# Final stage of a decoder step: residual sums of the last six tiles on GpSimd, VectorE gating two tiles ahead

## The chip, the cores and the metric

The kernel runs on one core of a Trainium2 chip. Its metric is the device time of one execution in microseconds (us). The profiler records one execution: every instruction of TensorE (PE, with its weight loads as PEld), VectorE (DVE), ScalarE (ACT) and GpSimd (POOL), the DMA transfers, and SyncE (SP), which only issues transfers here.

## The reference, cut to what matters

The whole kernel is one layer of a decoder step: modulated norms, a mixer of convolution and sparse attention, and a mixture of experts with two experts per token. The change lies behind all that, in the stage that brings the expert outputs back to their tokens:

```python
yb = lax.map(expert_block, (xb, blk_e)).reshape(n_blocks * MOE_BLOCK, D)
y = yb[dest] * sw[:, None]                       # the two experts' rows of a token, weighted
f = jax.ops.segment_sum(y, tok, num_segments=T)  # and added
...
xp = xp + ga2p * f[:n_p]                         # gate and residual sum
xs = xs + ga2s * f[n_p:]
y_prompt = rms_norm(xp, final_g)                 # final norm
y_sample = rms_norm(xs, final_g)
```

There are 1024 prompt rows and 8 sample rows of 1024 float32 each.

## The kernel before, in words

`build` runs the stages one after the other with a barrier between them. The last one, `stage_combine` (tiles named `fin_...`), is the only one that the change touches. It works on `TT` = 9 tiles of rows in the order of `seq`: first the tile of 8 sample rows, then 8 tiles of 128 prompt rows. Here they are counted 0 to 8 in that order. The order on each engine is written out by hand, and semaphores tie the engines together:

- GpSimd issues two gathers for each tile (line 3038): the rows of the two experts, from `s_yb` in HBM into `y1` and `y2`. Every tile has its own buffers, so the 18 issues follow each other without a wait.
- SyncE loads the tile's residual rows `x2` (line 3023), the load of a tile waiting for the gathers of the tile before it. From tile 4 on, a store of the tile four before (line 3013), which waits for its norm, stands behind each load. The remaining stores end the stage.
- ScalarE first builds diagonal matrices of the routing weights (line 3051). Later, for each tile, it squares `x2` with a sum over the row (line 3056) and takes the root (line 3058).
- TensorE multiplies the two gathered tiles by their diagonals and adds them in PSUM, in two halves of 512 columns (line 3071). PSUM holds four tiles (`F`), so tile i waits for the gate of tile i - 4.
- VectorE has two functions. `add(i)` multiplies the PSUM halves by the gate vector into `f1` (line 3099, here called the gate) and adds that to `x2` (line 3103, the add). `norm(i)` takes a reciprocal of the root (line 3112) and multiplies `x2` by it and by the gain of the final norm into one of four output buffers (line 3113, the norm).

VectorE runs `add` one tile ahead of `norm`:

```python
            add(0)
            for t in range(TT):
                if t + 1 < TT:
                    add(t + 1)
                norm(t)
```

so the root of tile t is taken on ScalarE while VectorE gates and adds tile t + 1. `f1` has two buffers.

Of the kernel before, what the change touches and what calls it, by code (L numbers as in the profile page):

```python
# [6 lines left out]
ALU = mybir.AluOpType  # L7
# [7 lines left out]
P = 128  # L15
D = 1024
# [20 lines left out]
TT = NT + 1  # L37
# [17 lines left out]
def rows_of(t):  # L55

    return P if t < NT else NB
# [2906 lines left out]
def stage_combine(nc, a, rt):  # L2964
    with Scope(nc, "fin") as s:
# [10 lines left out]
        x2 = [s.sb(f"x2{i}", [P, D]) for i in range(TT)]  # L2976
        y1 = [s.sb(f"y1{i}", [P, D]) for i in range(TT)]
        y2 = [s.sb(f"y2{i}", [P, D]) for i in range(TT)]
        f1 = [s.sb(f"f1{i}", [P, D]) for i in range(2)]
        junk = s.sb("junk", [P, D])  # L2980
        stat = s.sb("stat", [P, TT, 3])
        NOUT = 4
# [10 lines left out]
        x_in = [s.sem(f"x_in{i}") for i in range(TT)]  # L2993
# [3 lines left out]
        gated = s.sem("gated")  # L2997
        summed = s.sem("summed")
# [3 lines left out]
        vch = s.sem("vch")  # L3002
        out_done = [s.sem(f"out_done{i}") for i in range(NOUT)]
        gain_in = s.sem("gain_in")
        block = s.block()
        seq = [TT - 1] + list(range(TT - 1))

        def store(sp, i):
# [6 lines left out]
        @block.sync  # L3015
        def _(sp):
            sp.dma_start(mods[:, :], a["s_mod"][0:NB, 5 * D:6 * D]).then_inc(const_in, 16)
            sp.dma_start(mod[:, :], a["s_mod"][NB:NB + 1, 5 * D:6 * D].to_broadcast([P, D])).then_inc(const_in, 16)
            for i, t in enumerate(seq):
                n = rows_of(t)  # L3020
                if i:
                    sp.wait_ge(y_in[i - 1], 32)
                sp.dma_start(x2[i][0:n, :], a["s_x2"][t * P:t * P + n, :]).then_inc(x_in[i], 16)
                if i == 0:
                    sp.dma_start(gf[:, :], a["final_g"].to_broadcast([P, D])).then_inc(gain_in, 16)
                if i >= LATE:
                    store(sp, i - LATE)
            for i in range(TT - LATE, TT):
                store(sp, i)
            for k in range(NOUT):  # L3030
                sp.wait_ge(out_done[k], 16 * len(range(k, TT, NOUT)))

        @block.gpsimd
        def _(pool):
            for i, t in enumerate(seq):
                n = rows_of(t)
                for k, dst in enumerate((y1, y2)):
                    pool.indirect_dma_start(dst[i][0:n, :], None, a["s_yb"],  # L3038
                                            bass.IndirectOffsetOnAxis(ap=slot[0:n, k, t:t + 1], axis=0)
                                            ).then_inc(y_in[i], 16)  # L3040

        @block.scalar
        def _(act):
            act.wait_ge(diff_ready, 1)
            act.activation(ex[:, :, :], dl[:, :, :], ACT.Exp).then_inc(exps, 1)
            act.activation(e21[:, :, :], diff[:, :, :], ACT.Exp).then_inc(exps, 1)
            act.wait_ge(wgt_ready, 1)
            for i, t in enumerate(seq):
                n = rows_of(t)
                for k in range(2):  # L3050
                    last = act.activation(diag[0:n, i, k, 0:n], ident[0:n, 0:n], ACT.Copy, scale=rt.wgt[0:n, k, t:t + 1])
                last.then_inc(diag_ready, 1)
            for i, t in enumerate(seq):
                n = rows_of(t)
                act.wait_ge(summed, i + 1)
                act.activation(junk[0:n, :], x2[i][0:n, :], ACT.Square, accum_out=stat[0:n, i, 0:1]).then_inc(ss, 1)  # L3056
                act.wait_ge(ss, i + 1)
                act.activation(stat[0:n, i, 1:2], stat[0:n, i, 0:1], ACT.Sqrt, bias=eps[0:n, :], scale=1.0 / D  # L3058
                               ).then_inc(root, 1)
# [15 lines left out]
        @block.vector  # L3075
        def _(dve):
            step = Chain(dve, vch)
            step(dve.memset(eps[:, :], EPS))
            step(dve.tensor_tensor(dl[:, :, :], rt.L[:, :, 0:NGR], rt.gm[:, :, :].to_broadcast([P, TT, NGR]), ALU.subtract))
            dve.tensor_tensor(diff[:, :, :], rt.m[:, 1], rt.m[:, 0], ALU.subtract).then_inc(diff_ready, 1)  # L3080
            dve.wait_ge(exps, 2)
            w1, w2 = (rt.wgt[:, k, :].rearrange("p (t o) -> p t o", o=1) for k in range(2))
            step(dve.tensor_reduce(pg[:, :, :], ex[:, :, :], AX, ALU.add))
            step(dve.scalar_tensor_tensor(out=pg[:, :, :], in0=e21[:, :, :], scalar=1.0, in1=pg[:, :, :],
                                          op0=ALU.add, op1=ALU.mult))
            step(dve.reciprocal(w1, pg[:, :, :]))
            dve.tensor_tensor(w2, w1, e21[:, :, :], ALU.mult).then_inc(wgt_ready, 1)
            dve.wait_ge(wgt_ready, 1)
            dve.wait_ge(const_in, 32)

            def add(i):
                t = seq[i]
                n = rows_of(t)
                m = (mod if t < NT else mods)[0:n, :]
                f, x = f1[i % 2][0:n, :], x2[i][0:n, :]
                dve.wait_ge(mixed, i + 1)
                for c in range(2):
                    cs = slice(c * 512, (c + 1) * 512)
                    last = dve.tensor_tensor(f[:, cs], F[i % 4][c][0:n, :], m[:, cs], ALU.mult)  # L3099
                last.then_inc(gated, 1)  # L3100
                dve.wait_ge(gated, i + 1)
                dve.wait_ge(x_in[i], 16)
                dve.tensor_tensor(x, x, f, ALU.add).then_inc(summed, 1)  # L3103

            def norm(i):
                n = rows_of(seq[i])
                dve.wait_ge(root, i + 1)
                if i == 0:
                    dve.wait_ge(gain_in, 16)
                if i >= NOUT:  # L3110
                    dve.wait_ge(out_done[i % NOUT], 16 * (i // NOUT))
                step(dve.reciprocal(stat[0:n, i, 2:3], stat[0:n, i, 1:2]))  # L3112
                dve.scalar_tensor_tensor(out=out[i % NOUT][0:n, :], in0=x2[i][0:n, :], scalar=stat[0:n, i, 2:3],  # L3113
                                         in1=gf[0:n, :], op0=ALU.mult, op1=ALU.mult).then_inc(normed, 1)

            add(0)
            for t in range(TT):
                if t + 1 < TT:
                    add(t + 1)
                norm(t)  # L3120


def build(nc, a):
    stage_front(nc, a)
    with Scope(nc, "one") as one:
        tile = FirstTile(one)
        stage_compress(nc, a, tile)
        with Scope(nc, "smi") as s:
            sample = SampleInputs(s)
            stage_prompt_attention(nc, a, sample, tile)  # L3130
            stage_sample_attention(nc, a, sample, tile)
    with Scope(nc, "rou") as s:
        rt = Routes(s)
        with Scope(nc, "wts") as w:
            weights = ExpertWeights(w, a)
            stage_merge_route(nc, a, rt, weights)
            stage_experts(nc, a, weights, rt)
        stage_combine(nc, a, rt)
# [72 lines left out]
```

## Time and profile before

| | us |
|---|---|
| median of 3 runs | 2163.52 |
| lowest, highest | 2159.65, 2164.01 |
| the profiled execution: its time | 2162.8 |
| the profiled execution: its span, first to last instruction | 2161.0 |
| busy in the span: TensorE, VectorE, ScalarE, GpSimd | 1907.8, 1287.3, 1073.4, 225.7 |

All times of instructions below are microseconds from the start of the span. The last stage's first instruction stands at about 2103.5, its last norm ends at 2156.6. The shares of busy time of the whole span say little of this stage, since it is 57 us of 2161; a timeline of the stage, one line per instruction or per run of equal instructions on an engine, says more. In such a line stand the start, the duration, the engine, the line of the kernel, the operation, what it writes and reads, the count, and in brackets how long the engine was idle before it and what ended that.

### The profile page before, as it was taken

Reading aid. Unit: us, or ns where it says so; the run is one execution under the profiler, and the core shown is the slowest. Engines: PE = TensorE matmul, PEld = TensorE weight load, DVE = VectorE, ACT = ScalarE, POOL = GpSimd, SP = SyncE. Lnnn points to the kernel's source line nnn. Section 1 sums busy time; section 2 is a strip of 40 time slices with the busy share of each in tenths; the row PEclk is TensorE's granted clock in tenths of the full one; section 3 lists DMA queues with packets and bytes.
Section 4 is the critical chain, followed back from the end, with each engine's and each line's share of the span. In section 5 each row is a group of like instructions: output and inputs, shape, how many; then the busy total and the mean of one; then the engine's idle time right before and its main releaser. Section 6 shows DMA issues by size and latency. Waiting matters only on the chain. (4 is left out here: it accounts for less than half of the span.)

```text
span 2161.0 us, 27814 instructions
## 1 busy us (share of the span) xinstructions
PE 1907.8 (88%) x9998; PEld 1487.0 (69%) x9998; DVE 1287.3 (60%) x1986; ACT 1073.4 (50%) x1684; POOL 225.7 (10%) x203
## 2 busy tenths in 40 slices
PE   6899995999988999888785999589999999997756
PEld 2799785999975667776332355478888888886642
DVE  1534423544434566677413566599888888885536
ACT  5312112444434577777122121368788887774533
POOL 0100000000001233333010000011000000000002
PEclk9999997999997999999888999699999999999877
DMA  8320126643133354202393522389999999997628
GB/s 295 80 98 34 58 77 234 230 186 128 47 87 126 109 167 135 67 30 50 80 217 142 211 103 83 145 336 421 426 416 418 415 415 412 415 365 272 258 92 324
DMA packets 155223, 443.14 MB, mean 205 GB/s; under 512 B 37306, under 2 KB 82174, under 8 KB 123426
## 3 DMA queue, kind: packets, MB, share of 16 engines
q1 hardware_dynamic: 136148, 341.04, 42.5%
q0 software_dynamic: 13792, 81.90, 11.2%
q10 hardware_dynamic: 5184, 18.88, 2.1%
q8 instruction: 62, 1.02, 0.2%
q14 instruction: 37, 0.30, 0.0%
HBM read 387.27 MB, written 58.70 MB: 206 GB/s over the span
## 5 line engine op out<-in xcount | busy, mean ns | idle before, releaser
L2820 DVE TENSOR_TENSOR moe_lo<-wts_raw,moe_hi 128x2048 fp32r<-128x2048 f32 x216 | 484.6, 2286 | 118.7 <-ACT moe_hi L2717 118.4
L2717 ACT ACTIVATE moe_hi<-wts_raw 128x2048 fp32r<-128x2048 f32 x216 | 402.6, 1915 | 95.7 <-DMA wts_raw<-in_w_gate 45.2
L949 DVE TENSOR_TENSOR cmp_xl<-cmp_bank,cmp_xh 128x512 fp32r<-128x512 f32 (+1 forms) x136 | 82.6, 668 | 120.0 <-ACT cmp_xh L903 119.9
L1419 POOL TENSOR_SCALAR att_prow<-att_prow,att_scale 128x640 f32<-128x640 f32 (+15 forms) x96 | 113.4, 1194 | 371.9 <-DVE att_scale L1554 371.9
L873 PE MATMUL cmp_hp<-cmp_xh,cmp_wh 128*128 128x256 f32 (+2 forms) x512 | 150.5, 294 | 0.0
L873 PE MATMUL cmp_hp<-cmp_xh,cmp_wl 128*128 128x256 f32 (+2 forms) x512 | 146.7, 287 | 0.0
L873 PE MATMUL cmp_hp<-cmp_xl,cmp_wh 128*128 128x256 f32 (+2 forms) x512 | 146.5, 286 | 0.0
L1527 DVE TENSOR_TENSOR att_pl<-att_pT,att_ph 128x512 fp32r<-128x512 f32 (+5 forms) x148 | 101.2, 688 | 72.1 <-ACT att_ph L1453 71.8
L2588 PE MATMUL moe_G<-moe_hi,moe_xh 128*128 128x512 f32 x288 | 116.6, 405 | 28.1 <-issue 25.0
L2022 POOL DMA_INDIRECT rou_xg<-s_h,rou_idx x36 | 50.9, 1414 | 814.8 <-PE moe_XT L2607 506.0
L2628 PE MATMUL moe_Y<-moe_hi,moe_hh 128*128 128x512 f32 x288 | 115.8, 402 | 18.9 <-issue 11.0
L1463 ACT ACTIVATE att_prow<-att_S,att_low 128x640 f32<-128x640 f32 (+15 forms) x192 | 107.5, 560 | 41.3 <-DVE att_low L1542 37.8
L2600 PE MATMUL moe_U<-moe_hi,moe_xh 128*128 128x512 f32 x288 | 115.6, 401 | 0.0
L2589 PE MATMUL moe_G<-moe_hi,moe_xl 128*128 128x512 f32 x288 | 115.2, 400 | 0.0
L2590 PE MATMUL moe_G<-moe_lo,moe_xh 128*128 128x512 f32 x288 | 115.1, 400 | 0.0
L2629 PE MATMUL moe_Y<-moe_hi,moe_hl 128*128 128x512 f32 x288 | 114.8, 398 | 0.0
L2630 PE MATMUL moe_Y<-moe_lo,moe_hh 128*128 128x512 f32 x288 | 114.7, 398 | 0.0
L2602 PE MATMUL moe_U<-moe_lo,moe_xh 128*128 128x512 f32 x288 | 112.4, 390 | 0.0
L2601 PE MATMUL moe_U<-moe_hi,moe_xl 128*128 128x512 f32 x288 | 112.2, 390 | 0.0
L1542 DVE TENSOR_REDUCE att_low<-att_S 128x1 f32<-128x640 f32 (+14 forms) x184 | 98.6, 545 | 16.3 <-PE att_S L1376 15.7
L1453 ACT ACTIVATE att_ph<-att_pT 128x512 fp32r<-128x512 f32 (+5 forms) x148 | 87.5, 594 | 36.4 <-PE att_pT L1345 35.9
L441 PE MATMUL fro_ps<-fro_xh,fro_wh 128*128 128x344 f32 x288 | 93.3, 324 | 9.9 <-DVE fro_xl L565 8.0
(450 smaller groups left out, 4372.2 us busy)
## 6 DMA issues: line engine op xcount, KB each, us to landing
wts_raw<-in_w_gate SPq DMA_DIRECT2D x72, 1024.0 KB, 6.9
wts_raw<-in_w_up SPq DMA_DIRECT2D x72, 1024.0 KB, 7.6
wts_raw<-in_w_down SPq DMA_DIRECT2D x72, 1024.0 KB, 8.4
s_yb<-moe_y ACTq DMA_DIRECT2D x36, 512.0 KB, 7.7
smi_kvs<-in_w_ada SPq DMA_DIRECT2D x8, 2048.0 KB, 8.2
fro_wraw<-in_w_ada SPq DMA_DIRECT2D x4, 2048.0 KB, 12.1
s_yb<-att_zero SPq DMA_DIRECT2D x1, 8192.0 KB, 33.0
fro_wraw<-in_w_in SPq DMA_DIRECT2D x12, 512.0 KB, 5.5
```

Source lines behind the costliest of these rows:

```text
L873: last = pe.matmul(hp[u % 2][:, 0:n], lhs[:, w, :], rhs[:, u % 3, at], start=(r == 0 and t == 0 and m == 0), stop=(r == 1 and t == 7 and m ...
L1419: last = pool.tensor_scalar(row, row, scale[:, grp, h:h + 1], None, ALU.mult)
L2588: pe.matmul(G[:, :], xh[k][:, c, :], wh, start=(c == 0), stop=False)
L2589: pe.matmul(G[:, :], xl[k][:, c, :], wh, start=False, stop=False)
L2590: last = pe.matmul(G[:, :], xh[k][:, c, :], wl, start=False, stop=(c == KT - 1))
L2600: pe.matmul(U[:, :], xh[k][:, c, :], wh, start=(c == 0), stop=False)
L2602: last = pe.matmul(U[:, :], xh[k][:, c, :], wl, start=False, stop=(c == KT - 1))
L2628: pe.matmul(Y[part][:, :], hh[:, c, :], wh, start=(c == 0), stop=False)
L2629: pe.matmul(Y[part][:, :], hl[:, c, :], wh, start=False, stop=False)
L2630: last = pe.matmul(Y[part][:, :], hh[:, c, :], wl, start=False, stop=(c == KD - 1))
L2717: act.activation(hi[p][half][:, :], raw[p][half][:, :], ACT.Copy).then_inc(hi_ready[p], 1)
L2820: dve.tensor_tensor(lo[p][half][:, :], raw[p][half][:, :], hi[p][half][:, :], ALU.subtract).then_inc(lo_ready[p], 1)
```

## The change: what it does

For tiles 0 to 2 (`OWN` = 3) nothing moves to another engine. For tiles 3 to 8 the add is done by GpSimd, behind its 18 gathers, once the gate of the tile is done and its `x2` is there; ScalarE's square then waits for a new semaphore, `added`, in place of `summed`. `f1` has four buffers (`NF`) in place of two, and from tile 7 on the gate waits until GpSimd has added the tile four before. VectorE runs `add`, which for tiles 3 to 8 is the gate alone, two tiles ahead of `norm` in place of one.

```diff
-        f1 = [s.sb(f"f1{i}", [P, D]) for i in range(2)]
+        f1 = [s.sb(f"f1{i}", [P, D]) for i in range(4)]
...
+        added = s.sem("added")
         block = s.block()
+        OWN = 3
+        NF = 4
...
         @block.gpsimd
...
+            for i in range(OWN, TT):
+                n = rows_of(seq[i])
+                x = x2[i][0:n, :]
+                pool.wait_ge(gated, i + 1)
+                pool.wait_ge(x_in[i], 16)
+                pool.tensor_tensor(x, x, f1[i % NF][0:n, :], ALU.add).then_inc(added, 1)
...
         @block.scalar
...
-                act.wait_ge(summed, i + 1)
+                if i < OWN:
+                    act.wait_ge(summed, i + 1)
+                else:
+                    act.wait_ge(added, i + 1 - OWN)
...
         @block.vector
...
-                f, x = f1[i % 2][0:n, :], x2[i][0:n, :]
+                f, x = f1[i % NF][0:n, :], x2[i][0:n, :]
+                if i >= OWN + NF:
+                    dve.wait_ge(added, i + 1 - OWN - NF)
                 dve.wait_ge(mixed, i + 1)
...
                 last.then_inc(gated, 1)
-                dve.wait_ge(gated, i + 1)
-                dve.wait_ge(x_in[i], 16)
-                dve.tensor_tensor(x, x, f, ALU.add).then_inc(summed, 1)
+                if i < OWN:
+                    dve.wait_ge(gated, i + 1)
+                    dve.wait_ge(x_in[i], 16)
+                    dve.tensor_tensor(x, x, f, ALU.add).then_inc(summed, 1)
...
             add(0)
+            add(1)
             for t in range(TT):
-                if t + 1 < TT:
-                    add(t + 1)
+                if t + 2 < TT:
+                    add(t + 2)
                 norm(t)
```

On VectorE, before the change, from the add of tile 1 to the add of tile 3 (`fin_x21` is `x2` of tile 1, `fin_f11` the second buffer of `f1`, `fin_F20` the first half of the third PSUM buffer):

```order
L3103 TENSOR_TENSOR fin_x21<-fin_x21,fin_f11 128x1024
L3112 RECIPROCAL fin_stat<-fin_stat 8x1
L3113 SCALAR_TENSOR_TENSOR fin_out0<-fin_x20,fin_stat,fin_gf 8x1024
L3099 TENSOR_TENSOR fin_f10<-fin_F20,fin_mod 128x512
L3099 TENSOR_TENSOR fin_f10<-fin_F21,fin_mod 128x512
L3103 TENSOR_TENSOR fin_x22<-fin_x22,fin_f10 128x1024
L3112 RECIPROCAL fin_stat<-fin_stat 128x1
L3113 SCALAR_TENSOR_TENSOR fin_out1<-fin_x21,fin_stat,fin_gf 128x1024
L3099 TENSOR_TENSOR fin_f11<-fin_F30,fin_mod 128x512
L3099 TENSOR_TENSOR fin_f11<-fin_F31,fin_mod 128x512
L3103 TENSOR_TENSOR fin_x23<-fin_x23,fin_f11 128x1024
```

and with the change, from the add of tile 1 to the gate of tile 4:

```order
L3118 TENSOR_TENSOR fin_x21<-fin_x21,fin_f11 128x1024
L3113 TENSOR_TENSOR fin_f12<-fin_F20,fin_mod 128x512
L3113 TENSOR_TENSOR fin_f12<-fin_F21,fin_mod 128x512
L3118 TENSOR_TENSOR fin_x22<-fin_x22,fin_f12 128x1024
L3127 RECIPROCAL fin_stat<-fin_stat 8x1
L3128 SCALAR_TENSOR_TENSOR fin_out0<-fin_x20,fin_stat,fin_gf 8x1024
L3113 TENSOR_TENSOR fin_f13<-fin_F30,fin_mod 128x512
L3113 TENSOR_TENSOR fin_f13<-fin_F31,fin_mod 128x512
L3127 RECIPROCAL fin_stat<-fin_stat 128x1
L3128 SCALAR_TENSOR_TENSOR fin_out1<-fin_x21,fin_stat,fin_gf 128x1024
L3113 TENSOR_TENSOR fin_f10<-fin_F00,fin_mod 128x512
L3113 TENSOR_TENSOR fin_f10<-fin_F01,fin_mod 128x512
```

The gate and add of tile 2 now stand ahead of the norm of tile 0, and from tile 3 on a norm follows each gate directly, with no add between.

On GpSimd, with the change, the end of its queue in the stage (`fin_y18` and `fin_y28` are the gathered rows of tile 8):

```order
L3041 DMA fin_y18<-s_yb,rou_slot 128x1024
L3041 DMA fin_y28<-s_yb,rou_slot 128x1024
L3049 TENSOR_TENSOR fin_x23<-fin_x23,fin_f13 128x1024
L3049 TENSOR_TENSOR fin_x24<-fin_x24,fin_f10 128x1024
L3049 TENSOR_TENSOR fin_x25<-fin_x25,fin_f11 128x1024
L3049 TENSOR_TENSOR fin_x26<-fin_x26,fin_f12 128x1024
L3049 TENSOR_TENSOR fin_x27<-fin_x27,fin_f13 128x1024
L3049 TENSOR_TENSOR fin_x28<-fin_x28,fin_f10 128x1024
```

Before the change the queue ended with the gathers; the six adds, tiles 3 to 8, now stand behind the last of them.

## Rows read from the trace of the kernel before

**Rows 1.** Chain of waits, 2090 to 2165 us, shares of the stretch by line.

```profile
by line: issue 18.5%; PE fin_F L3071 17.2%; DVE fin_f L3099 13.0%; DMA fin_y<-s_yb,rou_slot 7.3%; DVE fin_x L3103 6.7%; DVE fin_out L3113 3.6%; ACT fin_junk L3056 1.5%; DVE fin_stat L3112 1.4%; POOL fin_y L3038 1.2%; ACT fin_stat L3058 0.4%
```

**Rows 2.** Timeline of the last stage, VectorE: tiles 5 and 6, and the end.

```profile
2143.33 1.28 DVE L3099 TENSOR_TENSOR fin_f<-fin_F,fin_mod 128x512 f32<-128x512 f32 x2
...
2144.64 1.23 DVE L3103 TENSOR_TENSOR fin_x<-fin_x,fin_f 128x1024 f32<-128x1024 f32 x1
...
2145.78 0.15 DVE L3112 RECIPROCAL fin_stat<-fin_stat 128x1 f32<-128x1 f32 x1
...
2145.97 1.29 DVE L3113 SCALAR_TENSOR_TENSOR fin_out<-fin_x,fin_stat,fin_gf 128x1024 f32<-128x1024 f32 x1
...
2147.18 1.28 DVE L3099 TENSOR_TENSOR fin_f<-fin_F,fin_mod 128x512 f32<-128x512 f32 x2
...
2151.03 1.28 DVE L3099 TENSOR_TENSOR fin_f<-fin_F,fin_mod 128x512 f32<-128x512 f32 x2
...
2152.34 1.23 DVE L3103 TENSOR_TENSOR fin_x<-fin_x,fin_f 128x1024 f32<-128x1024 f32 x1
...
2155.31 1.28 DVE L3113 SCALAR_TENSOR_TENSOR fin_out<-fin_x,fin_stat,fin_gf 128x1024 f32<-128x1024 f32 x1
```

**Rows 3.** The same timeline, ScalarE after the last add.

```profile
2153.60 1.06 ACT L3056 ACTIVATE fin_junk<-fin_x 128x1024 f32<-128x1024 f32 x1 [2.38 <-DVE fin_x L3103]
...
2154.78 0.29 ACT L3058 ACTIVATE fin_stat<-fin_stat,fin_eps 128x1 f32<-128x1 f32 x1
```

**Rows 4.** The same timeline, TensorE and its weight loads.

```profile
2111.13 36.94 PE L3071 MATMUL fin_F<-fin_y,fin_diag 8*8 8x512 f32 x72 [13.08 <-DMA fin_y<-s_yb,rou_slot]
...
2143.62 0.19 PEld L3071 LDWEIGHTS fin_F<-fin_y,fin_diag 128*128 128x128 f32 x1 [0.24 <-issue]
...
2147.06 0.19 PEld L3071 LDWEIGHTS fin_F<-fin_y,fin_diag 128*128 128x128 f32 x1 [0.24 <-issue]
```

**Rows 5.** Busy time by engine of one stretch: start:end, length, engines (instructions), granted clock, DMA.

```profile
core 0: us, PE busy (x) PEld busy (x) DVE busy (x) ACT busy (x) POOL busy (x), PEclk, DMA share, GB/s
...
2124.00:2148.00 24.00, 24.00 (x57) 10.33 (x55) 23.50 (x32) 8.66 (x18) 2.83 (x3) 1.00 0.92 371
```

**Rows 6.** Groups by line and form, GpSimd, whole span: busy us, mean ns | idle before.

```profile
L1419 POOL TENSOR_SCALAR att_prow<-att_prow,att_scale 128x1024 f32<-128x1024 f32 x4 | 11.3, 2844 | 13.3 <-DVE att_scale L1554 13.3
...
L1419 POOL TENSOR_SCALAR att_prow<-att_prow,att_scale 128x8 f32<-128x8 f32 x4 | 1.2, 311 | 117.5 <-DVE att_scale L1554 117.5
```

**Rows 7.** Timeline of the last stage, GpSimd's gather issues and VectorE's adds.

```profile
2119.57 1.21 DVE L3103 TENSOR_TENSOR fin_x<-fin_x,fin_f 8x1024 f32<-8x1024 f32 x1
...
2120.43 1.17 POOL L3038 DMA_INDIRECT fin_y<-s_yb,rou_slot  x1 [0.30 <-issue]
...
2121.90 0.94 POOL L3038 DMA_INDIRECT fin_y<-s_yb,rou_slot  x1 [0.30 <-issue]
...
2125.40 1.23 DVE L3103 TENSOR_TENSOR fin_x<-fin_x,fin_f 128x1024 f32<-128x1024 f32 x1
...
2125.63 1.81 POOL L3038 DMA_INDIRECT fin_y<-s_yb,rou_slot  x1 [0.30 <-issue]
```

**Rows 8.** Timeline, attention stage, 836 to 842 us; last row: line 1523, ns min/median/max.

```profile
836.57 0.16 DVE L1554 TENSOR_TENSOR att_scale<-att_scale,att_z 128x4 f32<-128x4 f32 x1
...
836.82 3.74 POOL L1419 TENSOR_SCALAR att_prow<-att_prow,att_scale 128x640 f32<-128x640 f32 x2 [3.31 <-DVE att_scale L1554]
...
839.35 0.37 ACT L1445 ACTIVATE smi_cw<-att_pT 9x256 f32<-9x256 f32 x1 [2.88 <-PE att_pT L1335]
...
839.76 0.41 DVE L1523 TENSOR_TENSOR smi_cw<-smi_cw 9x256 f32<-9x256 f32 x1 [2.92 <-ACT smi_cw L1445]
...
L1523 DVE TENSOR_TENSOR smi_cw<-smi_cw x16: 411/412/415, 664.0 to 839.8; 9x256 f32<-9x256 f32 x16
```

**Rows 9.** Timeline of the last stage, SyncE's load of tile 5; then DMA issues by line.

```profile
2128.38 0.33 SPq L3023 DMA_DIRECT2D fin_x<-s_x  x1
...
fin_x<-s_x SPq DMA_DIRECT2D x8, 512.0 KB, 6.6
```

## The prediction, on record before any run

> **What bounds the kernel now.** The change touches only the last stage, so I read that stage alone. First the chain of waits of the stretch from 2090 us on: 18.5% of it is "issue", 17.2% the TensorE line, 13.0% VectorE's gate, 6.7% its add, 3.6% its norm [rows 1]; the chain starts on TensorE and ends on VectorE. So the two engines have to be set against each other per tile. Tiles are counted 0 to 8 in the order of the stage; tile 0 has 8 rows.
>
> VectorE, in the timeline [rows 2]: gate at 2143.33, add at 2144.64, reciprocal at 2145.78, norm at 2145.97, and the next gate at 2147.18 by the same step. A tile takes 3.85 us (2151.03 less 2143.33 is 7.70 for two). The add takes 1.23 of it.
>
> TensorE, in the same timeline [rows 4]: its products of the stage are one unbroken group of 36.94 us from 2111.13, so the last ends at 2148.07. Weight loads at 2143.62 and 2147.06 are eight apart, which is one tile: 3.44 us. In the stretch 2124 to 2148 it is busy for 24.00 of 24.00 us at a granted clock of 1.00, which is the level of 2.4 GHz, and VectorE for 23.50 [rows 5]. The reader is to see that VectorE is the slower of the two by only 0.41 us a tile: by the last tile it is 2.96 us late (gate at 2151.03, product ready at 2148.07). That is all that a faster VectorE can win before TensorE takes over.
>
> After the last gate comes a chain that nothing covers: add from 2152.34 for 1.23, ScalarE's square and root to 2155.07 [rows 3], reciprocal, last norm from 2155.31 to 2156.59 [rows 2]. From the end of the last add to the end of the last norm it is 3.02 us. The profiled execution took 2162.8 us, so 6.21 us follow the last norm (the last store among them). It stands 0.7 us below the median of the three runs, 2163.5.
>
> **The change part by part.** Six adds leave VectorE: its tile becomes gate 1.28, 0.10 to the norm, norm 1.28, in all 2.7 us, less than TensorE's 3.44. VectorE then waits for TensorE, and gate i starts at about 2148.10 less 3.44 for each tile that is still to come; the last gate runs from 2148.10 to 2149.38. Gain at that point: 2.93 us.
>
> Six adds go to GpSimd. The trace has no such add there. Bounds: below, VectorE's own add of this shape, 1.23 us [rows 2]; above, GpSimd's multiply of a 128x1024 tile by one number per row, 2.84 us [rows 6], taken twice because an add reads two tiles, 5.7 us. I take 2.84: same engine, same shape, and the multiply grows by 2.5 ns per element from 0.31 us at 8 elements [rows 6], so it is the work and not the start that costs. The Trainium skill, GPSIMD Engine Reference, section 3.1, gives 4497 ns for an add of 2048 elements per partition; half of that is an estimate of about 2.25 us, and the forecast would be 0.5 us faster than before instead of even. No run here shows that figure yet.
>
> Does the add run beside the norm? VectorE's norm reads two SBUF tiles, and the trace shows what a VectorE operation of that kind does to GpSimd: an undisturbed gather issue takes 0.94 us, but the one at 2120.43, 0.35 us before VectorE's add of tile 0 ends, takes 1.17, and the one at 2125.63, 1.00 us before the add of tile 1 ends, takes 1.81 [rows 7]. Both end 0.81 us after VectorE's operation does: GpSimd stood until VectorE was through. A GpSimd add is released 0.09 us after the gate (the step from 836.73 to 836.82 [rows 8]), the norm starts 0.10 us after it, and the gather rows place GpSimd's first read some 0.13 us after its start (0.94 less 0.81). So the norm is first, and each add waits until it ends, 1.40 us after the gate.
>
> And an add that already runs when the next norm comes? The one near case is in the attention stage [rows 8]: two multiplies fill GpSimd from 836.82 for 3.74 us, and VectorE's bias add, two SBUF inputs, starts at 839.76 in the midst of the second, 0.04 us after ScalarE has released it, and takes 0.41 us as all 16 of its kind do (411 to 415 ns). Neither was held. It is a small one (9 rows), but the only one, and I let norms pass running adds.
>
> The sum. Add i ends 1.40 + 2.84 = 4.24 us after gate i, and the next add could not start before 3.44 + 1.40 = 4.84, so GpSimd keeps up. The last add ends at 2149.38 + 4.24 = 2153.62, before at 2153.57; the last norm at 2156.64, before at 2156.59. In terms: 2.93 won at the gate, 1.61 lost on the add (2.84 less 1.23), 1.37 lost by waiting for the norm: +0.05 us. On the median: **2163.5 us**.
>
> Edits that I cost at nothing. The buffers: GpSimd's add of tile 3 is over at 2136.8, gate 7 wants its buffer at 2144.7. TensorE's wait for gate 4 before tile 8: 2135.6 against 2144.6. The adds stand behind 18 gathers in GpSimd's queue, but the last is issued by 2127.4 [rows 7] and gate 3 ends at 2132.6. Norm 0 moves behind add 2, to 2130.1, and with it on SyncE's queue the store of tile 0 and, behind it, the load of x for tile 5, which was issued at 2128.38 and would be at 2131.9; with the median 6.6 us to landing [rows 9] it is there at 2138.5, and add 5 is released at 2139.1. That cover is 0.6 us thin; if it is gone, the add waits by what is missing, and two later tiles have as little.
>
> **The rivals.**
> 1. No holding at all. The add starts 0.09 after the gate, the last one ends at 2152.31, and the end is 1.3 us earlier: 2162.2; with the add at its lower bound of 1.23 it is 2160.6. Against it stand the two stretched gathers; for it the undisturbed bias add.
> 2. Add and norm exclude each other, norm first. Then a tile costs GpSimd and norm together: 2.84 + 1.28 + 0.07 = 4.19 us against TensorE's 3.44. Add 3 ends at 2136.84, the five after it at 4.19 each, the last at 2157.8, the last norm at 2160.8: 4.2 us slower, 2167.7. If the running add is stretched by the norm instead of holding it up, the end of the last add is 5.1 us late, 2168.6. The point where this decides is an add of about 2.1 us, from which the two no longer fit in 3.44.
> 3. Add and norm exclude each other, and the add is first. Then everything of a tile is in line: gate 1.28, 0.09, add 2.84, 0.05, norm 1.28 less 0.08 of overlap = 5.46 us against 3.85 before. Gate 3 ends at 2132.6, the last at 2159.9, the last add at 2162.8, and the three norms then left follow in a row until 2166.8: 10.2 us slower, 2173.7. It decides if GpSimd takes its inputs within some 0.01 us of the release, which the gathers' 0.13 speaks against. The Trainium skill, SBUF — State Buffer, section Who interferes with whom, states such a rule: VectorE instructions with two SBUF inputs and GpSimd instructions that read SBUF exclude each other for a whole instruction, and whoever starts first has it. It would make cases 2 or 3 of this change. By the gathers the trace agrees with one half of that rule, by the bias add not with the other.
> 4. The add costs far more than the multiply, up to 5.7 us: from 3.44 on GpSimd sets the pace. Six adds from 2134.0 end at 2168.2, 14.6 us slower, 2178.1.
>
> **How the numbers follow.** About 0.2% (4.3 us) is what a measurement of this kernel can tell from no change; the three runs span 4.4 us. Chances: forecast 0.40, rival 1 0.22, rival 2 0.23, rival 3 0.10, rival 4 0.05. Faster by over 0.2% needs more than the 2.9 us that TensorE leaves even with a cheap add: 0.03, for chance in the runs. Slower: rivals 3 and 4 whole, and about half of rival 2, which lies at the bound: 0.27. The rest, 0.70, is no difference. The range goes from rival 1 with its cheap add (2160.6) to rival 2 (2168.6) and leaves out rivals 3 and 4, 0.15.
>
> **What would show it.** In the profile after, VectorE's gates should start 3.44 us apart, each idle before it released by TensorE, and the last at 2148.1. GpSimd's adds should show about 2.8 us, or 4.1 with the wait for the norm in it; norms should stay at 1.28. Norms that start or last longer while an add runs mean rival 2; a tile of 5.5 us with the norm behind the add means rival 3; adds that follow each other without a gap mean rival 4. If the last gate is still at 2151 or later, the forecast is wrong at its first step; if ScalarE or GpSimd waits for a load of x, at the last.

## The result, and the profile after

The changed kernel takes 2168.64 us (median of 20 runs) against 2162.89 for the kernel before (20 runs): the ratio is 1.0025, 95% interval 1.0016 to 1.0035. It is slower by 5.75 us. The forecast was no difference, and the time itself lies 0.04 us beyond the upper end of the range (2168.6).

The two profiled executions differ by only 2.4 us of span, because the stages ahead of this one, which are the same in both, ended 2.3 us earlier in the one after. So the stage is measured by itself: D is the time from the end of TensorE's last product to the end of the last norm. Before, it was 2156.59 less 2148.07 = 8.52 us. After, by the timeline of the last stage below, it is 2159.25 (2157.97 + 1.28) less 2144.91 (2108.64 + 36.27) = 14.34. The difference is 5.8 us, as much as the medians differ by. Counted from VectorE's first instruction of the stage, the last norm came 4.9 us later than before (57.87 less 52.93), because TensorE happened to be through 0.9 us sooner in the execution after; D leaves that out.

The timeline of the last stage after the change, TensorE, GpSimd, VectorE and ScalarE (columns as in the rows of before); line 3113 is the gate, 3128 the norm, 3049 GpSimd's add:

```profile
2108.64 36.27 PE L3083 MATMUL fin_F<-fin_y,fin_diag 8*8 8x512 f32 x72 [12.86 <-DMA fin_y<-s_yb,rou_slot]
...
2142.30 1.27 DVE L3113 TENSOR_TENSOR fin_f<-fin_F,fin_mod 128x512 f32<-128x512 f32 x2
...
2143.65 2.34 POOL L3049 TENSOR_TENSOR fin_x<-fin_x,fin_f 128x1024 f32<-128x1024 f32 x1 [2.36 <-DVE fin_f L3113]
2143.68 3.40 DVE L3128 SCALAR_TENSOR_TENSOR fin_out<-fin_x,fin_stat,fin_gf 128x1024 f32<-128x1024 f32 x1
...
2146.03 1.06 ACT L3068 ACTIVATE fin_junk<-fin_x 128x1024 f32<-128x1024 f32 x1 [3.22 <-POOL fin_x L3049]
...
2147.00 1.27 DVE L3113 TENSOR_TENSOR fin_f<-fin_F,fin_mod 128x512 f32<-128x512 f32 x2
...
2148.20 0.15 DVE L3127 RECIPROCAL fin_stat<-fin_stat 128x1 f32<-128x1 f32 x1
2148.35 2.34 POOL L3049 TENSOR_TENSOR fin_x<-fin_x,fin_f 128x1024 f32<-128x1024 f32 x1 [2.36 <-DVE fin_f L3113]
2148.38 3.39 DVE L3128 SCALAR_TENSOR_TENSOR fin_out<-fin_x,fin_stat,fin_gf 128x1024 f32<-128x1024 f32 x1
...
2151.69 1.27 DVE L3113 TENSOR_TENSOR fin_f<-fin_F,fin_mod 128x512 f32<-128x512 f32 x2
...
2157.97 1.28 DVE L3128 SCALAR_TENSOR_TENSOR fin_out<-fin_x,fin_stat,fin_gf 128x1024 f32<-128x1024 f32 x1
```

The groups by line and form of the same stage, busy us and mean ns of one:

```profile
L3128 DVE SCALAR_TENSOR_TENSOR fin_out<-fin_x,fin_stat,fin_gf 128x1024 f32<-128x1024 f32 x8 | 23.0, 2870 | 0.3
...
L3049 POOL TENSOR_TENSOR fin_x<-fin_x,fin_f 128x1024 f32<-128x1024 f32 x6 | 14.0, 2342 | 17.1 <-DVE fin_f L3113 17.1
...
L3113 DVE TENSOR_TENSOR fin_f<-fin_F,fin_mod 128x512 f32<-128x512 f32 x16 | 10.2, 677 | 3.5 <-PE fin_F L3083 3.5
```

What to see. A tile now takes 4.70 us (gates at 2142.30, 2147.00, 2151.69), where it took 3.85 [rows 2]. VectorE has lost the add, and its gate is as long as it was, but the norm has grown from 1.29 us [rows 2] to 3.40. Each of the six norms beside an add begins some 0.03 us after it (2148.35 and 2148.38), and ends 1.08 us after that add does (2151.77 against 2150.69). The add itself takes 2.34 us in all six tiles. Of the eight norms of 128 rows, those of tiles 1 to 6 stand beside the six adds and last 3.40, the two behind the last add 1.28, which makes the mean of 2870 ns. VectorE is counted as busy while it stands, so the busy time of the stage shows nothing of this; the mean of one instruction does.

In the chain of waits of the stage the add on GpSimd does not appear at all; the norm has the larger share, and more of it is "issue":

```profile
by line: issue 23.2%; PE fin_F L3083 20.6%; DVE fin_out L3128 12.5%; DVE fin_f L3113 10.7%; DMA fin_y<-s_yb,rou_slot 6.9%; DVE fin_stat L3127 1.3%; POOL fin_y L3041 1.2%; DVEq L3126 0.1%; DVE fin_x L3118 0.0%; POOLq L84 0.0%
```

So the chain names the instruction that stood, not the one that made it stand.

### The profile page after: what moved, and what is told of

Its sections match the earlier page's. It is cut to its first block and busy times, and to the rows that moved or that the text cites. A ratio compares the mean times of both kernels' runs of the same rounds, so it can differ in the third digit from the quotient of the medians.

```text
span 2163.4 us, 27816 instructions
## 1 busy us (share of the span) xinstructions
PE 1899.2 (88%) x9998; PEld 1483.7 (69%) x9998; DVE 1292.6 (60%) x1980; ACT 1073.6 (50%) x1684; POOL 240.0 (11%) x209
## 3 DMA queue, kind: packets, MB, share of 16 engines
q8 instruction: 62, 1.02, 0.2%
```

## The experiments

All are edits of the changed kernel. Lines of each come from its own profile. Theory A, formed from the profile above: the add and the norm exclude each other, and whoever starts first goes through. Its rivals: B, both run and slow each other down; C, an add on GpSimd costs VectorE something whatever VectorE does; and rival D (a letter only, not the time D), the order two tiles ahead is what costs. The table gives the two ends that the time D is made of, in us, each from one profiled execution. The ratios to the kernel before are of repeated runs (12 of each of runs 1 to 4; runs 5 to 10 ran once each). Those of runs 1 to 4 cannot be told from 1; the intervals of runs 2 to 4 lie below that of the changed kernel, run 1's overlaps it, so what run 1 won is read from D.

| run | TensorE's last product ends | last norm ends | D | ratio (95% interval) |
|---|---|---|---|---|
| before | 2148.08 | 2156.59 | 8.5 | 1 |
| changed | 2144.91 | 2159.26 | 14.3 | 1.0025 (1.0016 to 1.0035) |
| 1, add behind the norm | 2147.83 | 2157.11 | 9.3 | 1.0008 (0.9996 to 1.0019) |
| 2, gain in PSUM | 2151.22 | 2158.06 | 6.8 | 0.9997 (0.9986 to 1.0009) |
| 3, adds back on VectorE | 2151.57 | 2160.82 | 9.3 | 1.0001 (0.9989 to 1.0014) |
| 4, gain in PSUM, last add back | 2150.15 | 2156.37 | 6.2 | 0.9992 (0.9979 to 1.0005) |
| 5, norm on 9 rows | 2145.59 | 2159.92 | 14.3 | |
| 6, multiply on GpSimd | 2150.39 | 2158.91 | 8.5 | |
| 7, norm just ahead | 2152.81 | 2160.82 | 8.0 | |
| 8, copy on GpSimd | 2153.49 | 2159.89 | 6.4 | |
| 9, add in two halves | 2141.95 | 2151.25 | 9.3 | |
| 10, multiply by a constant | 2150.22 | 2157.64 | 7.4 | |

**1. The add behind the norm.**

```diff
                 pool.wait_ge(gated, i + 1)
+                pool.wait_ge(normed, i - 1)
```

> The add of tile i on GpSimd also waits for the norm of tile i - 2, so a norm is never released together with an add; nothing else differs from the changed kernel. D is the time from the end of TensorE's last product to the end of the last norm: 8.52 us before, 14.34 with the change. Theory A (add and norm exclude each other for a whole instruction, and whoever starts first has it): adds stay at 2.34 us, norms are 1.28 us or held only by the rest of a running add (some 0.3 us), a tile takes add + norm + 0.1 = 3.7 us in place of 4.70, D is about 9.6 us, the kernel within 0.1% of before. Theory B (both run together and slow each other down): adds beside no norm become clearly shorter than 2.34 us, and D is under 9 us. Theory C (GpSimd's add costs VectorE something wherever it runs, the gate too): gates lengthen beyond 1.28 us and D stays over 12 us.

Timeline, GpSimd's add, the gate beside it, the norm that follows:

```profile
2141.00 1.29 DVE L3114 TENSOR_TENSOR fin_f<-fin_F,fin_mod 128x512 f32<-128x512 f32 x2
...
2141.06 2.35 POOL L3050 TENSOR_TENSOR fin_x<-fin_x,fin_f 128x1024 f32<-128x1024 f32 x1 [1.22 <-DVE fin_out L3129]
...
2142.40 2.09 DVE L3129 SCALAR_TENSOR_TENSOR fin_out<-fin_x,fin_stat,fin_gf 128x1024 f32<-128x1024 f32 x1
...
2144.51 1.29 DVE L3114 TENSOR_TENSOR fin_f<-fin_F,fin_mod 128x512 f32<-128x512 f32 x2
...
2151.75 2.34 POOL L3050 TENSOR_TENSOR fin_x<-fin_x,fin_f 128x1024 f32<-128x1024 f32 x1 [1.21 <-issue]
...
2152.27 2.89 DVE L3129 SCALAR_TENSOR_TENSOR fin_out<-fin_x,fin_stat,fin_gf 128x1024 f32<-128x1024 f32 x1
```

The norm starts 1.34 us into an add and ends 1.08 us after it (2144.49 against 2143.41), as in the changed kernel; the add takes 2.35. A norm that starts 0.52 us into an add lasts longer, 2.89, and it too ends 1.07 us after the add (2155.16 against 2154.09). A gate, which reads one tile from PSUM and one from SBUF, keeps its 1.29 beside an add. That is A, and neither B nor C: the add is no shorter without a norm beside its start, and the norm alone stands, for as long as is left of the add. The wait for a running add also shows that the forecast's view, norms passing running adds, does not hold.

**2. The gain of the norm in PSUM.**

```diff
-        F = [[s.ps(f"F{i}{c}", [P, 512]) for c in range(2)] for i in range(4)]
+        F = [[s.ps(f"F{i}{c}", [P, 512]) for c in range(2)] for i in range(3)]
+        gfp = s.ps("gfp", [P, D])
...
+                last = act.activation(gfp[:, cs], gf[:, cs], ACT.Copy)
...
-                                         in1=gf[0:n, :], op0=ALU.mult, op1=ALU.mult).then_inc(normed, 1)
+                                         in1=gfp[0:n, :], op0=ALU.mult, op1=ALU.mult).then_inc(normed, 1)
```

> As the changed kernel, but the gain of the final norm is copied once to PSUM by ScalarE, so that a norm reads one tile from SBUF and one from PSUM; PSUM then holds three tiles of products in place of four. Theory A with its second half (what collides is the second SBUF input of the norm): norms take 1.28 us beside running adds, adds 2.34, gates are 3.44 us apart and released by TensorE, D is about 6.8 us, the kernel 1.8 us faster than before (0.1%). Theory C, or a hold that does not hang on the second SBUF input: norms still take about 3.4 us, a tile 4.7, D stays near 14.3 us, 0.25% slower than before.

Groups by line and form:

```profile
L3135 DVE SCALAR_TENSOR_TENSOR fin_out<-fin_x,fin_stat,fin_gfp 128x1024 f32<-128x1024 f32 x8 | 10.2, 1281 | 0.3
...
L3051 POOL TENSOR_TENSOR fin_x<-fin_x,fin_f 128x1024 f32<-128x1024 f32 x6 | 14.1, 2355 | 10.3 <-DVE fin_f L3120 10.3
```

VectorE's waits in the stage (waiting line, releaser: us in total, times, longest):

```profile
DVE fin_f L3120 <- PE fin_F L3090: 19.5, 8, 11.9
```

The same norm with one of its two tiles in PSUM takes 1.28 us beside adds that still start 0.03 us ahead of it, and VectorE now waits for TensorE at eight gates. D is 6.8, as A's second half has it. The second SBUF input of the norm is what collides. It is not the writing: norm and add both still write to SBUF here.

**3. The adds back on VectorE,** with the order and the buffers of the change:

```diff
-        OWN = 3
+        OWN = TT
```

> Only the order and the four buffers of the change: all nine adds are back on VectorE, which still gates two tiles ahead. If the loss comes from GpSimd alone (theories A, B, C): a tile takes 3.85 us as before, VectorE idles some 0.9 us once before gate 2 since norm 0 no longer fills that gap, D is about 9.2 us, the kernel 0.6 us slower than before, no difference to be measured. If the order two ahead is what costs (rival D: norms late, loads of x late behind the stores): D over 12 us and waits for loads of x show.

D is 9.3 as expected, and the time is that of before. With all adds on VectorE, the order two tiles ahead costs 0.7 us at the end (norms 6, 7 and 8 are left after the last add) and not more: rival D falls.

**4. The gain in PSUM, and the last add back on VectorE.** What differs from run 2, without the semaphores:

```diff
-            for i in range(OWN, TT):
+            for i in range(OWN, TT - 1):
...
-                if i < OWN:
+                if i < OWN or i == TT - 1:
...
-                if t + 2 < TT:
+                if t + 2 < TT - 1:
                     add(t + 2)
+                if t == TT - 2:
+                    add(TT - 1)
                 norm(t)
```

> As the kernel with the gain in PSUM, and the last tile's gate and add are both on VectorE, with norm 6 ahead of them. Theory A: norms at 1.28 us, the last add 1.23 in place of 2.34 with no release of GpSimd between, D about 6.1 us, 2.4 us faster than before (0.11%), at the bound of what can be told. Theory C: D near 13 us, slower than before by 0.2%.

Timeline, three gates:

```profile
2136.45 1.29 DVE L3122 TENSOR_TENSOR fin_f<-fin_F,fin_mod 128x512 f32<-128x512 f32 x2 [0.37 <-PE fin_F L3092]
...
2139.89 1.29 DVE L3122 TENSOR_TENSOR fin_f<-fin_F,fin_mod 128x512 f32<-128x512 f32 x2 [0.76 <-PE fin_F L3092]
...
2143.32 1.29 DVE L3122 TENSOR_TENSOR fin_f<-fin_F,fin_mod 128x512 f32<-128x512 f32 x2 [0.76 <-PE fin_F L3092]
```

Gates are 3.44 us apart, TensorE's tile, and D is 6.2, the shortest of all: 2.3 us less than before. It is faster than the changed kernel (its interval ends at 1.0005, that of the changed kernel begins at 1.0016), but 12 runs do not tell it from the kernel before.

**5 and 6. Why was the bias add of the attention stage not held?** Two of the ways in which that case differs from the norm beside an add, tried one by one.

```diff
+            for k in range(NOUT):
+                step(dve.memset(out[k][:, :], 0.0))
...
-                dve.scalar_tensor_tensor(out=out[i % NOUT][0:n, :], in0=x2[i][0:n, :], scalar=stat[0:n, i, 2:3],
-                                         in1=gf[0:n, :], op0=ALU.mult, op1=ALU.mult).then_inc(normed, 1)
+                h = n if i < 1 else 9
+                dve.scalar_tensor_tensor(out=out[i % NOUT][0:h, :], in0=x2[i][0:h, :], scalar=stat[0:h, i, 2:3],
+                                         in1=gf[0:h, :], op0=ALU.mult, op1=ALU.mult).then_inc(normed, 1)
```

> As the changed kernel, but the norms of tiles 1 to 8 compute 9 rows of 128 and leave the other rows of the output at zero (output buffers are cleared once at the start of the stage, while VectorE is idle). It asks why the bias add of the attention stage, 9 rows and two SBUF inputs, was not held by a running multiply on GpSimd. Theory A with any number of rows: norms still take about 3.4 us beside an add, D about 14.3 us. Rival E (few rows are not held): norms take 1.27 us and D is near 6.8 us.

```diff
-                pool.tensor_tensor(x, x, f1[i % NF][0:n, :], ALU.add).then_inc(added, 1)
+                pool.tensor_scalar(x, f1[i % NF][0:n, :], eps[0:n, :], None, ALU.mult).then_inc(added, 1)
```

> As the changed kernel, but GpSimd's six instructions multiply the gated tile by one number per row in place of adding it to the residual, so the residual sum of tiles 3 to 8 is left out. It is the other way in which the bias add of the attention stage differs: there GpSimd's instruction was such a multiply, which reads one tile. Theory A for every GpSimd instruction that reads SBUF: multiplies 2.84 us, norms about 3.9 us, a tile 5.2 us, D about 17.5 us. Rival F (the multiply does not keep VectorE out): norms 1.28 us, gates 3.44 us apart, D about 7.3 us.

Groups by line and form, first of the norm on 9 rows:

```profile
L3131 DVE SCALAR_TENSOR_TENSOR fin_out<-fin_x,fin_stat,fin_gf 9x1024 f32<-9x1024 f32 x8 | 22.9, 2866 | 0.3
```

and of the run with the multiply on GpSimd, with its first multiply and the norm beside it from the timeline:

```profile
L3128 DVE SCALAR_TENSOR_TENSOR fin_out<-fin_x,fin_stat,fin_gf 128x1024 f32<-128x1024 f32 x8 | 10.3, 1285 | 0.3
...
L3049 POOL TENSOR_SCALAR fin_x<-fin_f,fin_eps 128x1024 f32<-128x1024 f32 x6 | 20.8, 3488 | 5.1 <-DVE fin_f L3113 5.1
...
2135.05 3.92 POOL L3049 TENSOR_SCALAR fin_x<-fin_f,fin_eps 128x1024 f32<-128x1024 f32 x1 [5.13 <-DVE fin_f L3113]
2135.05 1.28 DVE L3128 SCALAR_TENSOR_TENSOR fin_out<-fin_x,fin_stat,fin_gf 128x1024 f32<-128x1024 f32 x1
```

Few rows help nothing: 9 rows are held as 128 are. With the multiply the norms are free (1285 ns), and the multiply has become longer, from 2.84 [rows 6] to 3.49 us: here the norm came first and GpSimd waited (the first of the six, which starts together with its norm, took 3.92). Norms and gates are as rival F has them, D is not (8.5 in place of 7.3). Nor does the run show that a norm passes a multiply that has just begun: a multiply gets in when the norm ahead of it ends, and the next norm starts 1.02 us after that or later (the closest is at 2154.20, where the norm ahead ended at 2153.18).

**7. The norm just ahead of the add.**

```diff
                 pool.wait_ge(gated, i + 1)
+                pool.wait_ge(vch, 4 + i)
```

> As the changed kernel, but the add of tile i on GpSimd also waits for the reciprocal that stands directly before the norm of tile i - 2 on VectorE, so the norm and the add are released by the same event and the norm, with the shorter way, should be ahead by some 0.05 us; the add is not made to wait for the norm's end. Theory A (who starts first has it, either way): norms released beside an idle GpSimd take 1.28 us, adds show about 3.5 us with the wait in them (or 2.34 behind the norm), D is near 9.3 us as where the add waited for the norm's end. Rival G (GpSimd's add always goes ahead of a norm, also of one that has begun): norms 3.4 us, D about 14.4 us.

Groups by line and form:

```profile
L3050 POOL TENSOR_TENSOR fin_x<-fin_x,fin_f 128x1024 f32<-128x1024 f32 x6 | 20.1, 3367 | 5.5 <-DVE fin_stat L3128 5.4
...
L3129 DVE SCALAR_TENSOR_TENSOR fin_out<-fin_x,fin_stat,fin_gf 128x1024 f32<-128x1024 f32 x8 | 12.1, 1517 | 0.3
```

Timeline, one norm and the add beside it:

```profile
2150.88 1.28 DVE L3129 SCALAR_TENSOR_TENSOR fin_out<-fin_x,fin_stat,fin_gf 128x1024 f32<-128x1024 f32 x1
...
2150.97 3.40 POOL L3050 TENSOR_TENSOR fin_x<-fin_x,fin_f 128x1024 f32<-128x1024 f32 x1
```

Now the add stands, 3.37 us in place of 2.34, and the norms at 2147.37, 2150.88 and 2154.31 take 1.285 us, while a few that come before an add is through are held by its rest (1.54, 1.41, and 2.77 the norm of tile 7). So the first one goes through either way; rival G falls. D is 8.0, below the expected 9.3: an add that has waited for the norm is over 2.20 us after it (2150.97 + 3.40 against 2150.88 + 1.29), where one released by the norm's end in run 1 was over after 2.50 (0.15 + 2.35), and the shorter one is out of the way of most of the next norms. GpSimd starts 0.11 us behind the norm here (the first time at 2137.58 against 2137.47) and 0.03 ahead of it in the changed kernel; these 0.14 us are worth 6.3 of the stage.

**8. A copy in place of the add.**

```diff
-                pool.tensor_tensor(x, x, f1[i % NF][0:n, :], ALU.add).then_inc(added, 1)
+                pool.tensor_copy(x, f1[i % NF][0:n, :]).then_inc(added, 1)
```

> As the changed kernel, but GpSimd copies the gated tile in place of adding it, so the residual sum of tiles 3 to 8 is left out. Measured so far: the add (two tiles read) holds the norm, the multiply by one number per row (one tile read) does not and is only late at its own start. Theory H (what holds VectorE is that GpSimd reads two tiles): the copy behaves as the multiply, norms 1.28 us, D between 6.5 and 8.5 us. Rival I (the multiply alone is an exception): norms are held to the copy's end, beyond 2 us, and D is over 9 us.

Timeline:

```profile
2148.23 1.04 POOL L3049 COPY fin_x<-fin_f 128x1024 f32<-128x1024 f32 x1 [2.33 <-DVE fin_f L3113]
2148.27 2.08 DVE L3128 SCALAR_TENSOR_TENSOR fin_out<-fin_x,fin_stat,fin_gf 128x1024 f32<-128x1024 f32 x1
```

The copy reads one tile and holds the norm all the same, 2.08 less 1.28 = 0.80 us. Theory H falls, though D (6.4) comes within 0.1 of its bounds; rival I has the hold right and D wrong: with a copy this short the hold costs nothing at the end.

**9. The add in two halves.**

```diff
-                pool.tensor_tensor(x, x, f1[i % NF][0:n, :], ALU.add).then_inc(added, 1)
+                f = f1[i % NF][0:n, :]
+                for c in range(2):
+                    cs = slice(c * 512, (c + 1) * 512)
+                    last = pool.tensor_tensor(x[:, cs], x[:, cs], f[:, cs], ALU.add)
+                last.then_inc(added, 1)
```

> As the changed kernel, but each add on GpSimd is two adds of 512 columns, one after the other with no wait between them. Theory A with release at the end of each instruction: a norm waits for the first half only, some 1.2 us, and takes about 2.3 us; the second half waits for the norm and runs beside the next gate; a tile takes 3.8 us in place of 4.70, D about 9.5 us. Rival J (GpSimd keeps VectorE out from one instruction to the next when they follow without a gap): norms stay at 3.4 us or more, D at 14.4 us.

Timeline, the first half of an add, the norm beside it, and the second half:

```profile
2141.12 1.27 POOL L3052 TENSOR_TENSOR fin_x<-fin_x,fin_f 128x512 f32<-128x512 f32 x1
2141.14 2.33 DVE L3132 SCALAR_TENSOR_TENSOR fin_out<-fin_x,fin_stat,fin_gf 128x1024 f32<-128x1024 f32 x1
...
2142.35 2.25 POOL L3052 TENSOR_TENSOR fin_x<-fin_x,fin_f 128x512 f32<-128x512 f32 x1
```

The norm waits for one half (2.33 us) and then goes ahead of the second, which takes 2.25. D is 9.3 as expected. What is held is held per instruction; rival J falls.

**10. A multiply by a constant.**

```diff
-                pool.tensor_tensor(x, x, f1[i % NF][0:n, :], ALU.add).then_inc(added, 1)
+                pool.tensor_scalar(x, f1[i % NF][0:n, :], 0.5, None, ALU.mult).then_inc(added, 1)
```

> As the kernel in which GpSimd multiplies in place of adding, but by a constant in the instruction, not by a number per row that it reads from SBUF; the residual sum of tiles 3 to 8 is again left out. So far the add and the copy hold a norm to their end and the multiply by a number per row does not. Theory K (it is the per-row number that makes the multiply different): the multiply by a constant is as quick as the copy (about 1.0 us) or up to 2.84 us, and holds the norm to its end, norms 2.0 to 3.9 us. Rival L (it is the kind of instruction): it takes about 2.8 us or 3.4 with a wait at its start, norms are 1.28 us.

Timeline:

```profile
2148.45 2.77 POOL L3049 TENSOR_SCALAR fin_x<-fin_f 128x1024 f32<-128x1024 f32 x1 [0.63 <-DMA fin_x<-s_x]
2148.48 2.09 DVE L3128 SCALAR_TENSOR_TENSOR fin_out<-fin_x,fin_stat,fin_gf 128x1024 f32<-128x1024 f32 x1
```

Neither K nor L as stated. The norm is held, but it ends at 2150.57, ahead of the multiply's end at 2151.22: it stood 0.81 us, as long as beside the copy, of a multiply of 2.77. So the copy and the multiply by a constant, which both read one tile of 1024 columns, hold the norm for the same 0.8 us or so, though one lasts 1.04 us and the other 2.77; the add, which reads two, holds it for 2.14 (3.40 less 1.285, and the 0.03 by which it is ahead). That the hold is the time of the reading is my inference from these three. Of the copy (0.21 us), the add (0.20) and the half of run 9 (0.20) the hold seems to end the same 0.2 us before the instruction does; that may as well be the start of the norm itself, before its first read, and then these three hold it to their end. Only the multiply by a constant shows a hold that is over long before.

With that, run 6 and the bias add fit A. In run 6 the norm was first, the multiply was held at its start, and the next norm came 1.02 us or more after that and was not held. In the attention stage the second multiply began at about 838.7 and the bias add 1.07 us later [rows 8]; the multiply has only 640 columns there. Whether a multiply by a number per row holds a norm in its first part, as the one by a constant does, no run shows. Not shown either is why it let the norm go first while the other three did not; all four were released by the same event. The two started closest together there (2135.05 for both), but the first multiply by a constant, 0.01 us ahead of its norm (2134.87 and 2134.88), held it all the same.

## Why the prediction was wrong, point by point

- **VectorE against TensorE: right.** Gates came 3.44 us apart, each released by TensorE, as soon as nothing held the norm (runs 2 and 4). In the changed kernel they never got there.
- **The price of the add: mis-sized.** Taken as 2.84 us from the multiply, it measured 2.34. The sum also let an add that had waited for a norm take its full time behind it; it took 2.20 (run 7), just as the forecast's own gather rows have 0.81 us left of 0.94. The estimate of 2.25 from the Trainium skill, GPSIMD Engine Reference, section 3.1, was nearer. These sizes erred the other way and did not make the miss.
- **"So the norm is first, and each add waits until it ends": this is the step that failed.** The add is first, by 0.03 us. The releases were right (0.08 us after the gate for GpSimd, 0.11 for the norm). But the forecast set GpSimd's first read, 0.13 us after its start, against the norm's start: it put the time from the norm's start to the norm's own first read at nothing, without a reason. Read as the forecast read the gathers, that time is 0.20 us: a held norm ends 1.08 us after the add and takes 1.28 alone. The 0.13 of the gathers holds for an add as well: 0.14, from 2.34 less the 2.20 of run 7. By these estimates the add reads 0.08 + 0.14 = 0.22 us after the gate and the norm 0.11 + 0.20 = 0.31, so the add is first; in run 7 the norm reads 0.20 after its own start and the add 0.11 + 0.14 = 0.25, so the norm is first. Both come out as measured. No run tells a late first read from a hold that ends a little early, so the 0.20 and the 0.14 stay estimates; that 0.03 us ahead is enough for the add, and 0.11 us ahead for the norm, is measured. That a running VectorE operation holds GpSimd, read from the stretched gathers, was right, and run 7 shows that with the norm first the sum comes out near the forecast: D 8.0 against 8.5 before, half a microsecond gained where the forecast, with its longer add, had none.
- **"I let norms pass running adds": failed too.** Run 1: a norm that comes 1.34 us into an add waits for its end. The bias add proved little: it came 1.07 us into a multiply, and from about there on (1.02 us) the norms of run 6 passed such a multiply too, while a copy or a multiply by a constant held them for its first 0.8.
- **Rival 3 is what happened.** Gate, add, norm in line; its 5.46 us a tile become 4.70 with the add at 2.34 and with the norm over 1.08 us after the add in place of 1.33. Its loss of 10.2 us becomes 5.8. It had a chance of 0.10. That the measured time came so near the upper end of the range is chance: that end was worked out for rival 2, and rival 3 was left out of the range. The rule of the Trainium skill, SBUF — State Buffer, section Who interferes with whom, named exactly this collision: an instruction with two SBUF inputs on VectorE, one that reads SBUF on GpSimd, and the order of issue decides. The runs agree with the order (changed kernel, run 7) and with the second input (run 2). With "for the whole instruction" (the same page, section SBUF: two separate sides) they agree within 0.2 us for the add (2.14 of 2.34 us) and not for the multiply by a constant (0.83 of 2.77).
- **Edits costed at nothing: right.** In the changed kernel ScalarE waits for nothing but the adds, and GpSimd's adds for nothing but the gates. The thin cover of the loads of x was not tried there, since its gates came later than forecast; in run 2, with gates 3.44 us apart, all six adds were released by a gate, none by a load.

In short: one of the rivals was the right mechanism, and it was given a low chance because the time before the first read was counted for one of the two engines only, at a place where 0.14 us decides about 6.

## What to carry to other kernels

Work moved from VectorE to GpSimd ran here beside VectorE's instructions with one SBUF input (the gates, and the norms of run 2), not beside those with two: sum the two as if they were on one engine, or put one of the two inputs in PSUM. Two instructions that one event releases on both engines race, and the outcome can set the pace of a loop: order them by a wait, as runs 1 and 7 do, which here brought the stage back to about where it was (D 9.3 and 8.0 against 8.5). In these profiles a held instruction shows as a longer one, not as a wait, so compare its mean with the same line of the kernel before.

## What the runs showed of the hardware that I had not expected

A multiply by a constant on GpSimd held VectorE's norm for 0.83 of its 2.77 us, no longer than a copy of 1.04 us did (0.83); beside an add of 2.34 it was 2.14, all 128x1024. A norm of 9 rows is held as long as one of 128 (mean 2866 and 2870 ns). And between two adds that stand ready one behind the other (run 9), the waiting norm goes first: the second half takes 2.25 us in place of 1.27.
